# Dilated keys and queries stored by residue instead of by position

### What is the reference?

```python
def dilated_group(q, k, v, window, dil, slopes):
    def to_blocks(t):
        # dilated subsequence r holds positions l*dil + r
        t = t.reshape(B, L, dil, H, D).transpose(0, 2, 1, 3, 4)
        ...
        return t.reshape(B, dil, nb, DIL_BLOCK, H, D)
    ...
    qb = to_blocks(q)
    kk = with_prev(to_blocks(k))          # previous block and own block
    vv = with_prev(to_blocks(v))
    s = jnp.einsum('brnqhd,brnkhd->brnhqk', qb, kk) * (D ** -0.5)
    ...
    p = jnp.exp(s - lse[..., None])
    o = jnp.einsum('brnhqk,brnkhd->brnqhd', p, vv)
```

### What does the change do?

The evictions of keys and queries of the stride-4 and stride-16 groups, and of the values of the stride-16 group, write each chunk in the order residue, then position within the residue, and read PSUM in a permuted order for it. Score matmuls, halo matmuls and transposes then address 128 adjacent columns.

```diff
--- before.py
+++ after.py
@@ -524,16 +524,18 @@
                 for kc in range(16):
                     mm(b, b.t[:, 0:TW], wctx[i].t[:, kc, :], ht.t[:, kc, :], kc == 0, kc == 15, [wctx[i], ht])
                 dst = (kctx, vstage)[i % 2][i // 2]
+                d_ap = dst.t[:, :].rearrange("p (r q) -> p r q", r=16)[:, :, 16 * j:16 * j + 16]
+                b_ap = b.t[:, 0:TW].rearrange("p (q r) -> p r q", r=16)
                 if i % 2 == 0:
-                    act(dst, dst.t[:, t0:t0 + TW], b.t[:, 0:TW], AF.Copy, [b])
+                    act(dst, d_ap, b_ap, AF.Copy, [b])
                 else:
-                    P.op("dve", lambda E: E.tensor_copy(out=dst.t[:, t0:t0 + TW], in_=b.t[:, 0:TW]), reads=[b], writes=[dst])
+                    P.op("dve", lambda E: E.tensor_copy(out=d_ap, in_=b_ap), reads=[b], writes=[dst])
             return rope, kv, q, ctx, tails
 
         def vctx_batch(i):
             s, a = i // 2, i % 2
             for k in range(8):
-                src = vstage[s].t[:, sl(a * 8 + k, 128, 16)]
+                src = vstage[s].t[:, (a * 8 + k) * 128:(a * 8 + k + 1) * 128]
                 P.op("pe", lambda E, k=k, src=src: E.transpose(tbank_t[:, k * 128:(k + 1) * 128], src, ident.t[:]),
                      reads=[vstage[s], ident], writes=[tbank])
             act(vctx[s], vctx[s].t[:, a * 8:a * 8 + 8, :], tbank_t[:, :].rearrange("p (a b) -> p a b", b=128), AF.Copy, [tbank])
@@ -775,7 +777,14 @@
             qb, qj = qsel(s, g)
             dst = (qb, kT[g], vT2)[kind]
             dT = (qj[j], kTj[g][j], vT2)[kind]
-            evict(dT, dst.t[:, t0 + c0 - base:t0 + 512 - base], b, b.t[:, 0:n])
+            if g == 0 or n < 512:
+                evict(dT, dst.t[:, t0 + c0 - base:t0 + 512 - base], b, b.t[:, 0:n])
+            elif g == 1:
+                evict(dT, dst.t[:, t0 - base:t0 + 512 - base].rearrange("p (r q) -> p r q", r=4), b,
+                      b.t[:, :].rearrange("p (q r) -> p r q", r=4))
+            else:
+                evict(dT, dst.t[:, NOWN - base:SEQ - base].rearrange("p (r q) -> p r q", r=16)[:, :, 32 * (j - 4):32 * (j - 3)], b,
+                      b.t[:, :].rearrange("p (q r) -> p r q", r=16))
 
         def edge(kind, w):
             b = pb3[0].next()
@@ -791,7 +800,7 @@
 
         def v2_transposes(a):
             for i in range(8):
-                src = vT2.t[:, sl(a * 8 + i, 128, 16)]
+                src = vT2.t[:, (a * 8 + i) * 128:(a * 8 + i + 1) * 128]
                 P.op("pe", lambda E, i=i, src=src: E.transpose(tbank_t[:, i * 128:(i + 1) * 128], src, ident.t[:]),
                      reads=[vT2, ident], writes=[tbank])
             evict(Vtj[2][a], Vt[2].t[:, a * 8:a * 8 + 8, :], tbank, tbank_t[:, :].rearrange("p (a b) -> p a b", b=128))
@@ -822,15 +831,19 @@
                 return Vt[g].t[:, n - 15 if g == 0 else (n - 3) * 4 + r, :]
 
             def k_block(r, n):
-                if g == 2 and n == 0:
-                    return kctx[s].t[:, sl(r, 128, 16)]
-                return K.t[:, sl(n * 128 * dil + r - KBASE[g], 128, dil)]
+                if g == 2:
+                    return (K if n == 1 else kctx[s]).t[:, r * 128:r * 128 + 128]
+                k0 = n * 128 if g == 0 else n * 512 + r * 128
+                return K.t[:, k0 - KBASE[g]:k0 - KBASE[g] + 128]
+
+            def q_block(r, n):
+                q0 = n * 128 if g == 0 else (n * 512 + r * 128 if g == 1 else NOWN + r * 128)
+                return qT.t[:, q0 - HALO0:q0 - HALO0 + 128]
 
             def a_step():
                 for which, Sb in ((0, S0), (1, S1)):
                     for i, (r, n) in enumerate(units):
-                        qst = n * 128 * dil + r - HALO0
-                        mm(Sb, Sb.t[:, i * 128:(i + 1) * 128], k_block(r, n - which), qT.t[:, sl(qst, 128, dil)], True, True,
+                        mm(Sb, Sb.t[:, i * 128:(i + 1) * 128], k_block(r, n - which), q_block(r, n), True, True,
                            Kr + Qr)
                 tm, Pt = tmr3.next(), ptr3.next()
                 for w, Sb in ((0, S0), (1, S1)):
@@ -890,7 +903,8 @@
                 for i, (r, n, qa, nq, nk, _) in enumerate(us):
                     qst = (n * 128 + qa) * dil + r - HALO0
                     q_ap = qT.t[:, qst:qst + nq]
-                    mm(S0, S0.t[:, 2 * i:2 * i + nq], K.t[:, sl(n * 128 * dil + r - base, 128, dil)], q_ap, True, True, rd)
+                    k0 = (n * 128 if g == 0 else n * 512 + r * 128 if g == 1 else r * 128) - base
+                    mm(S0, S0.t[:, 2 * i:2 * i + nq], K.t[:, k0:k0 + 128], q_ap, True, True, rd)
                     if nk:
                         mm(S1, S1.t[0:nk, 2 * i:2 * i + nq], K.t[:, sl(((n - 1) * 128 + qa) * dil + r - base, nk, dil)], q_ap,
                            True, True, rd)
```

### Where does the old version spend its time?

The page is one execution under the profiler, slowest core; times in us unless marked ns, Lnnn a source line. Parts: engine busy times, 40 slices in busy tenths (PEclk is TensorE's granted clock), DMA queues, the critical chain, the costliest instruction groups (busy, mean ns, idle before and its releaser), DMA issues.

```text
span 4501.5 us, 80567 instructions; the slowest of 8 cores (4480.1 to 4501.5 us)
## 1 busy us (share of the span) xinstructions
PE 4319.2 (96%) x29968; PEld 2588.3 (57%) x29968; DVE 1824.4 (41%) x3333; ACT 1539.1 (34%) x2891; POOL 142.9 (3%) x241
## 2 busy tenths in 40 slices
PE   5989999997999999999999999999999999999998
PEld 4876666664656656555555555555555555555554
DVE  3454333220322322257522673226722377124762
ACT  2354666664222222144311442124411344013330
POOL 0000000000000000000000000000000000000000
PEclk8999999998999999999999999999999999999999
DMA  7975788797454444767666556766667665676554
GB/s 182 197 203 85 96 97 100 96 131 134 77 93 70 75 73 114 215 208 219 207 212 222 187 188 200 238 199 187 187 201 230 199 188 180 216 233 198 189 174 168
DMA packets 194033, 750.14 MB, mean 167 GB/s; under 512 B 28996, under 2 KB 51492, under 8 KB 184660
## 3 DMA queue, kind: packets, MB, share of 16 engines
q1 hardware_dynamic: 163140, 550.46, 38.8%
q0 software_dynamic: 30512, 194.53, 25.9%
HBM read 834.08 MB, written 138.96 MB: 216 GB/s over the span
## 4 chain that ended last, share of the span: by engine, by line
PE 86%; DMA 8%; SPq 2%; DVE 2%; issue 2%; ACT 1%; DVEq 0%; ACTq 0%; POOL 0%; POOLq 0%
PE wide L303 79%; PE bank L303 7%; DMA cs<-cosT 3%; DMA w<-w_gate_bf 2%; SPq L111 2%; DMA x<-xT 1%; ACT pt L312 0%; DVE on L686 0%; DMA MOs<-os 0%; DMA w<-w_omla_bf 0%; DMA wd<-w_dn_bf 0%; DVE x L318 0%; DVE h L318 0%; DVE pt L315 0%; ACT pt L1052 0%
## 5 line engine op out<-in xcount | busy, mean ns | idle before, releaser
L303 PE MATMUL wide<-h,w 128*128 128x410 bf16 (+1 forms) x10672 | 1934.3, 339 | 13.3 <-DMA w<-w_gate_bf 13.2
L303 PEld LDWEIGHTS wide<-h,w 128*128 128x128 bf16 x10672 | 1028.4, 98 | 876.4 <-issue 28.5
L303 PE MATMUL wide<-hid,wd 128*128 128x410 bf16 x3440 | 603.7, 337 | 0.6 <-DMA wd<-w_dn_bf 0.6
L318 DVE SCALAR_TENSOR_TENSOR ac<-u,vecs_sb,ac 128x410 f32<-128x410 f32 x860 | 551.6, 642 | 46.2 <-DVE ac L318 1.8
L312 ACT ACTIVATE ac<-u,vecs_sb 128x410 f32<-128x410 f32 x430 | 314.1, 731 | 538.0 <-DVE u L315 538.0
L303 PEld LDWEIGHTS wide<-hid,wd 128*128 128x128 bf16 x3440 | 334.8, 97 | 268.7 <-issue 2.3
L315 DVE TENSOR_TENSOR u<-wide,rs 128x410 f32<-128x410 f32 x430 | 251.0, 584 | 298.7 <-PE wide L303 239.6
L1052 ACT ACTIVATE pt<-wide,vecs_sb 128x1024 bf16<-128x1024 f32 x256 | 284.7, 1115 | 184.2 <-PE wide L303 174.5
L312 ACT ACTIVATE sq<-x 128x410 f32<-128x410 f32 (+1 forms) x166 | 138.6, 835 | 578.8 <-DVE x L315 525.0
L303 PE MATMUL wide<-qn,kh 128*128 128x512 bf16 (+1 forms) x960 | 311.2, 340 | 7.5 <-DVE vh L649 3.6
L303 PE MATMUL wide<-qp,kpe 128*128 128x512 bf16 (+1 forms) x960 | 309.0, 340 | 1.3 <-issue 1.3
(11 more groups left out here) (169 smaller groups left out, 3262.5 us busy)
## 6 DMA issues: line engine op xcount, KB each, us to landing
w<-w_up_bf SPq DMA_DIRECT2D x430, 512.0 KB, 4.3
w<-w_gate_bf SPq DMA_DIRECT2D x160, 512.0 KB, 4.3
wd<-w_dn_bf SPq DMA_DIRECT2D x80, 704.0 KB, 4.5
wd<-w_dn_bf SPq DMA_DIRECT2D x80, 672.0 KB, 4.6
w_up_bf<-w_up POOLq DMA_DIRECT2D x43, 1024.0 KB, 13.8
w<-w_out_bf SPq DMA_DIRECT2D x80, 512.0 KB, 4.6
x<-xT SPq DMA_DIRECT2D x16, 2048.0 KB, 16.0
w<-w_omla_bf SPq DMA_DIRECT2D x80, 256.0 KB, 5.3
```

The lines of the kernel that those rows point to most:

```text
L303: P.op("pe", lambda E: E.matmul(out_ap, lhsT=lhsT_ap, rhs=rhs_ap, start=start, stop=stop, **kw), reads=reads, writes=[out_T])
L318: P.op("dve", lambda E: E.scalar_tensor_tensor(out=out_ap, in0=in0, scalar=scalar, in1=in1, op0=op0, op1=op1), reads=reads, writes=[out_T])
```

### How fast was the old version?

| what | value |
|---|---|
| time, median of 3 runs | 4725.64 us (4492.82 to 5072.44) |
| time of the profiled execution | 4503.08 us |
| its span on the slowest core | 4501.5 us |
| mean granted TensorE clock, 8 cores | 0.985 to 0.989 |
| TensorE busy | 4319.2 us (96%) |
| VectorE, ScalarE busy | 1824.4 us (41%), 1539.1 us (34%) |
| chain that ended last | TensorE 86%, DMA 8%, VectorE 2%, ScalarE 1% |

### Did it help?

Faster: a run takes 0.52% less time than it did.

The changed kernel takes 0.9948 of the time of the kernel before, with a 95% interval of 0.993 to 0.9966: some 23 us less, with 15 to 31 us inside the interval. Its median is 4474.28 us in 7 runs (lowest 4471.33), against 4500.73 us in 7 runs of before (lowest 4490.25). The profiled execution took 4472.83 us, and its granted clock is 0.985 to 0.988 on the 8 cores, as before, so the gain is not one of clock.

A forecast was written before the change was run, and what follows sets the result against it. The prediction took TensorE's matmuls to bound the kernel where the change acts. From 4493 us timed and 4503 us profiled, 30 us of shorter matmuls less perhaps 2 us for evictions gave 4467 us, range 4440 to 4500 us.

The forecast's parts named there:

- What bounds the stage: From the dilated branch into the channel mixer: TensorE sets the end, 91.2% of the chain being score and accumulator matmuls.
- The gain on TensorE: Score matmuls of the dilated stage: contiguous reads save 22.4 us in stride-16 quads and 7.7 us in stride-4, 30 us.
- The transposes gain almost nothing: Transposes: the strided operand is the one loaded as weights, and eight already take 0.66 us, so almost no gain.
- The evictions: 84 dilated-stage evictions 0.35 us longer each, 64 first-stage copies half that: 40 us on ScalarE and VectorE, perhaps 2 reaching TensorE.
- the strongest way to a slower kernel: All 40 us of longer evictions hold TensorE up: sum +10 us, about 4505 us; no separate chance given.
- The sum: Whole kernel: 28 to 30 us less than 4493 us (shortest timed) and 4503 us (profiled), predicted 4467 us.

### Why was the prediction right, and which of its terms was off?

A quad is one attention step of four blocks of 128 queries, and the dilated stage is counted from the first to the last score matmul on own keys. The main cause of the measured outcome, 0.9948 of the time before (interval 0.993 to 0.9966), is that the score matmuls of the two wider groups no longer read their moving operand, the queries, at stride 4 or 16. With the queries alone stored by residue the kernel took 0.9951 of the time before and the dilated stage 606.45 us; with everything stored by residue it is 605.9 us, against 626.75 us before. With the keys and values alone stored by residue the kernel took 0.9993 of the time before (interval 0.9981 to 1.0006) and the stage 624.45 us.

**What bounds the stage.** The prediction said that TensorE sets the end where the change acts, so that a shorter matmul is a shorter kernel. It read this from the chain of waits after 1700 us, which holds no stride-16 quad. It was so there too before (94% of the chain from 1110 to 1700 us was TensorE's matmuls), but it ceased to hold in half of the stride-16 quads and a quarter of the stride-4 quads once the matmuls were short (83%).

**The gain on TensorE: 30 us, by 16 quads at 1.40 us and 16 at 0.48 us.** Right to the point. By the starts in the two traces a stride-16 quad's eight score matmuls went from 1.85 to 0.46 us and a stride-4 quad's from 0.93 to 0.46 us: 16 x 1.39 + 16 x 0.47 = 29.8 us. The Trainium skill, in "Advanced Engine Details and Errata", section "Memory Cachelines", says that SBUF reads keep full speed if at least two accesses fall on a 16-byte line. By that rule stride 4 in bfloat16, 8 bytes, would be free and only stride 16 slow; here it doubled the time, 0.93 us for eight against 0.46, and with the keys stored by residue and the queries alone strided it was still 0.91 to 0.93 us. The measurement decides against the rule for a moving operand.

**The transposes gain almost nothing.** Right: eight are busy 0.61 us instead of 0.66, although the load of the strided block as weights went from 148 to 98 ns. It is the same with keys: with strided keys and contiguous queries eight score matmuls took 0.50 us instead of 0.46.

**The evictions: 0.35 us more each, 40 us of work, of which 2 us would reach TensorE.** This term was mis-sized. The evictions did not get longer at all: 691 ns on VectorE before and after, 598 and 597 ns on ScalarE. The estimate was taken from a copy of 512 float32 columns that is permuted in its write to SBUF and takes 1042 ns; that it carries over to a permuted read of PSUM was assumed. The same section of the Trainium skill says that any non-contiguous PSUM pattern slows matmuls, and that every two consecutive elements should be contiguous for best throughput. These reads by VectorE and ScalarE break the second rule, and the rows show no loss. With no longer evictions, the strongest way to a slower kernel (all evictions holding TensorE up, about 4505 us) had nothing under it.

**What was given back instead: 8.9 us, in a new wait.** The step that the prediction left out is what the slow matmuls were hiding. VectorE moves the sums of the finished quad to two accumulators (about 1.0 us each) before it scales the scores of the next quad, and ScalarE then takes the exponentials. From the value matmuls to finished probabilities this loop took 5.72 us before and 5.67 us after, in a stride-16 quad. Before, TensorE needed 6.20 us for its own part of the step and never saw it; with short score matmuls it needed less than the loop, and waited 0.74 to 0.92 us in eight stride-16 quads and 0.60 to 0.80 us in four of stride 4. Its wait for probabilities rose from 5.0 to 13.9 us on the cores. That the order on VectorE is the reason was shown by the changed kernel with the scaling put ahead of the accumulator work: the wait fell to 3.4 us and the stage from 605.9 to 594.8 us.

**The sum.** 29.8 us of shorter matmuls and some 0.4 us of transposes (8 batches at 0.05 us), less 8.9 us of new waits, are 21.3 us; the stage got 20.85 us shorter. The match is closer than the account deserves, since a wait costs somewhat more between starts than its idle time shows (1.02 against 0.85 us in one quad). The prediction had 30 less 2 us, and 4467 us; measured are 4474.28 us, inside its range of 4440 to 4500 us. That it came so near is partly luck: the 2 us booked for evictions were not spent and stood in for part of the 8.9 us of waiting that it had not foreseen. The 2 or 3 us by which the whole kernel gained more than the stage lie within its interval and were not traced.

### What carries over to other kernels?

Where a matmul is short, read the spacing of its starts, and look first at the stride of its moving operand: stride 4 doubled and stride 16 quadrupled the time here, while the same strides in the operand that is loaded as weights cost next to nothing. The eviction from PSUM is a good place to put the order right, if a row of the same read shows that it costs nothing. Before booking a shorter matmul, measure the loop of the other engines that the step contains: here it was 0.5 us shorter than the step, so in half of the stride-16 quads the rest of the 1.39 us came only after VectorE was told to do first what TensorE waits for.

### What was not expected of the hardware?

A permuted read of PSUM, stride 4 or 16 in float32, into runs of 128 or 32 bfloat16 elements, is as fast as a plain one: 691 ns for 128 x 512 on VectorE and 597 ns on ScalarE. A strided weight load takes 148 ns instead of 98, and eight matmuls that follow one another with such loads still take 0.50 us, where eight loads one after another would take 1.18 us: loads overlap with matmuls and with one another closely enough that their duration does not set the pace.
